# Where the attention scores stand in a pass: behind the conv blocks instead of between them, with the third pass's x on another queue and the first pass's bias on TensorE

## The chip, the cores and the metric

The kernel runs as one program on the 8 cores of one Trainium2 chip. Each core works on one of the 8 token streams and talks to no other core. The time of a run is the device time of the slowest core, in microseconds (us). Five engines of a core matter here: TensorE (PE) multiplies matrices, VectorE (DVE) and ScalarE (ACT) do the elementwise work, GpSimd (POOL) and SyncE (SP) issue most of the DMAs. Each engine runs its own list of instructions strictly in order, and semaphores tie the lists together.

## The reference

One layer of a streaming encoder over 8192 tokens per stream, with 16 meta tokens ahead of them and, on each core, a share of the sample rows:

```
xn = rms(h);  b, c, u, q, k, v = split(xn @ w_in)
y_conv = b * causal_conv3(c * u)                          # 512 channels
s = q @ k.T / 8 + rel_bias[head]                          # own chunk, two chunks back, 16 meta tokens
p = softmax(s with one sink per head);  y_attn = p @ v    # 8 heads, 2 kv heads
h = h + concat(rms(y_conv), rms(y_attn)) @ w_out
h = h + relu(rms(h) @ w_up)**2 @ w_down                   # 1024 -> 4096 -> 1024
y = rms(h)
```

## The kernel before

**Passes.** A stream is worked off in 17 passes. Pass 0 is narrow (16 meta tokens, 256 tokens, 64 sample rows), passes 1 to 15 have 512 tokens in 4 tiles of 128, and pass 16 has 256. Pass p does the in-projection and the attention of its own tokens and, interleaved with that on TensorE, the MLP of the tokens of pass p-1. A last stretch does the MLP of pass 16.

**What TensorE does in a pass.** The long steps ("mains") stand in one order: K, four q blocks and V; then the conv phase, twelve in-projection blocks of 8 matmuls each, as c, u, b for four channel blocks j; then the MLP as two halves, each with 16 `up` blocks (L792) and 8 `dn` blocks (L806). The in-projection matmuls are L566, V is L644. K of a pass comes first, so "K2" is the start of pass 2.

**The attention's short steps.** There are 16 in a full pass (4 tiles t with 4 head pairs j), and each runs through several engines. S writes the scores of two heads into one PSUM buffer SS, of which there is one (L696 over the window's keys, L697 over the meta keys). `mx` on VectorE adds the bias (L1137) and takes the row maximum (L1140). `ex` is the exponential on ScalarE (L975). `nr` on VectorE takes the reciprocal (L1149) and writes the normalized probabilities as Pm (L1155) and PP (L1157). S of the next pair waits until `nr` of the pair before has read SS. The probabilities are transposed (passes 0 and 1 by TensorE, L587; from pass 2 by a DMA transpose that SP issues, L1364), and PV and M multiply them with V (L724, L744). Z (L755) sums squares for a norm, and OC and OA (L766, L775) are the out-projection of the conv and the attention part. `hc` (L1175) and `ha` (L1183) on VectorE add these to the residual `s_xh`. The next norm, G (ACT L828 to L834, DVE L1063), is followed by a transposing DMA into `s_h1nT` (L1355), and that is what `up` reads.

**The conv phase on the other engines.** For each j VectorE multiplies c by u (`cu`, L1100 to L1112), does the taps (L1122) and multiplies by b (L1128). ScalarE writes y and its squares (`ycsq`, L968). TensorE sums the squares in four matmuls of one column (`zc`, L671).

**Who sets the order.** The class `Plan` writes every engine's list by hand. It walks through the mains with a clock of its own, `now`. Short steps are put in a list with due times (`later`), and one is taken off (`next_timed`) as soon as its due time is reached between two mains. Steps of the other engines are sorted by times that follow from TensorE's. `first` and `gap` set the due times of the 16 S of a pass, and `lag` those of PV and M.

**Weights and x.** At the start POOL's queue loads the in-projection and out-projection weights, and it casts the MLP weights in 16 pieces into DRAM scratch `w_s` (L1248). From there 16 pieces per pass are streamed into a ring of 4 slots, `s_ring` (L1261, also POOL). x of the passes from the third on (p of 2 and more) is loaded into one buffer, `s_stage`, by POOL (`XS`, L1271), normed (step A) and transposed by a DMA of SP (L1347). Step A of a sub-tile frees the stage for the next load.

**Bias tables.** In pass 0 TensorE builds the tables by a matmul. VectorE copies them to `bias`, and to BS for the sample rows (in the space of `s_hidT`, L1041), fills the masked parts (L1047, L1048), and `mx` of pass 0 adds them. PSUM for all but the scores and the small sums is taken from 4 rotating banks.

## Time and profile before

| | |
|---|---|
| median of 3 runs | 3036.5 us (3033.54 to 3109.84) |
| the profiled execution | 3034.57 us, span of its slowest core (core 2) 3033.0 us |
| spans of the 8 cores | 3010.6 to 3033.0 us |
| mean granted TensorE clock | 0.977 to 0.983 |
| busy on core 2 | PE 92%, DVE 59%, ACT 38%, POOL 9% |
| chain that ended last | PE 63%, DVE 16%, issue 7%, ACT 6%, DMA 6% |
| K of pass 0, 1, 2, 3 starts at | 22.5, 139.4, 324.05, 509.2 us |
| passes 3 to 15 (509.2 to 2812.1 us) | 173.7 to 181.9 us each |
| pass 16 starts, last matmul ends | 2812.1, 3017.4 us |

The span is the time from a core's first to its last instruction. The profiled execution's own time is 1.6 us longer than the span of its slowest core and 1.9 us below the median. All times of stretches below are of core 2.

### The profile page before, as it was taken

The numbers are of one execution on the slowest core, as the hardware profiler recorded it, in microseconds if no ns is written. First come the engines' busy times: TensorE is split into PE (matmuls) and PEld (weight loads), VectorE is DVE, ScalarE is ACT, GpSimd is POOL, SyncE is SP. The second block draws the span as 40 slices with busy tenths as digits, with TensorE's granted clock in tenths as the row PEclk, the third lists the DMA queues.
The fourth block names the chain that finished last, engine by engine and source line by source line (L and its number), as shares of the span: only waits on it lengthen the run. The fifth ranks groups of instructions, "written<-read, shape, count | busy, mean of one in ns | idle before, by whom it ended". The sixth has DMA issues, their size and how long they took to land.

```text
span 3033.0 us, 51792 instructions; the slowest of 8 cores (3010.6 to 3033.0 us)
## 1 busy us (share of the span) xinstructions
PE 2781.4 (92%) x15241; PEld 1288.2 (42%) x15525; DVE 1803.0 (59%) x3101; ACT 1165.8 (38%) x3035; POOL 264.8 (9%) x487
## 2 busy tenths in 40 slices
PE   5577899899999999999998999999999999999997
PEld 3344344344444434444443444434444444444544
DVE  5574474756656475665747566564756657474542
ACT  3452434434343343434334343433434343442322
POOL 2000001000000100001010000101000000100001
PEclk8698999999999999999999999999999999999999
DMA  9999566455565545555555556555555556545546
GB/s 172 118 152 199 146 166 190 108 161 148 159 159 147 190 127 153 154 153 166 148 188 128 147 161 153 165 139 184 142 146 163 153 167 167 182 105 150 161 148 221
DMA packets 358394, 476.78 MB, mean 157 GB/s; under 512 B 272760, under 2 KB 298976, under 8 KB 323312
## 3 DMA queue, kind: packets, MB, share of 16 engines
q0 software_dynamic: 90896, 403.70, 44.8%
q1 hardware_dynamic: 267232, 69.75, 15.2%
q8 instruction: 141, 2.31, 0.3%
q14 instruction: 125, 1.02, 0.1%
HBM read 399.32 MB, written 50.83 MB: 148 GB/s over the span
## 4 chain that ended last, share of the span: by engine, by line
PE 63%; DVE 16%; issue 7%; ACT 6%; DMA 6%; DVEq 1%; ACTq 0%; POOL 0%; another core or an unknown queue 0%; SPq 0%; POOLq 0%
PE p_bank L792 22%; PE p_bank L806 22%; PE p_bank L566 9%; ACT p_SS L975 3%; PE p_bank L766 3%; DVE s_stat L1140 3%; DVE p_SS L1137 3%; PE p_bank L775 2%; DVE s_tmp L1122 2%; DVE s_PP L1157 2%; DMA s_ring<-w_s 1%; DMA s_stage<-xp 1%; DMA s_PT<-s_PP 1%; DMA s_h1nT<-s_xb 1%; PE p_OO L724 1%
## 5 line engine op out<-in xcount | busy, mean ns | idle before, releaser
L792 PE MATMUL p_bank<-s_h1nT,s_ring 128*128 128x512 bf16 (+2 forms) x4247 | 935.4, 370 | 35.5 <-DVE s_xh L1175 12.5
L806 PE MATMUL p_bank<-s_ring,s_hidT 128*128 128x512 bf16 (+1 forms) x4077 | 920.7, 382 | 9.9 <-DMA s_ring<-w_s 2.2
L806 PEld LDWEIGHTS p_bank<-s_ring,s_hidT 128*128 128x128 bf16 (+1 forms) x4160 | 401.9, 99 | 481.6 <-issue 20.2
L792 PEld LDWEIGHTS p_bank<-s_h1nT,s_ring 128*128 128x128 bf16 x4352 | 406.3, 98 | 455.2 <-issue 31.0
L566 PE MATMUL p_bank<-s_xsT,s_WIN 128*128 128x512 bf16 (+2 forms) x2252 | 503.7, 375 | 16.3 <-DVE s_xh L1204 8.1
L1194 DVE TENSOR_TENSOR s_hidT<-s_rt 128x512 bf16<-128x512 f32 (+2 forms) x544 | 353.3, 660 | 245.7 <-ACT s_rt L1009 243.8
L975 ACT ACTIVATE p_SS<-p_SS,s_stat 128x273 f32<-128x273 f32 (+1 forms) x520 | 237.6, 457 | 640.8 <-DVE s_stat L1140 640.8
L1009 ACT ACTIVATE s_rt<-p_bank 128x512 f32<-128x512 f32 (+2 forms) x544 | 304.9, 575 | 430.8 <-PE p_bank L792 375.7
L566 PEld LDWEIGHTS p_bank<-s_xsT,s_WIN 128*128 128x128 bf16 x2312 | 220.2, 99 | 254.2 <-issue 26.3
L1261 POOL DMA_DIRECT2D s_ring<-w_s x272 | 144.0, 531 | 2098.2 <-PE p_bank L792 1305.1
L1204 DVE TENSOR_TENSOR s_xh<-p_bank,s_xh 128x512 f32<-128x512 f32 (+1 forms) x260 | 178.1, 685 | 181.9 <-PE p_bank L806 181.6
L828 ACT ACTIVATE s_xb<-s_xh 128x1024 bf16<-128x1024 f32 (+2 forms) x138 | 145.7, 1056 | 315.4 <-DVE s_xh L1204 222.4
L1137 DVE TENSOR_TENSOR p_SS<-p_SS,s_bias 128x546 f32<-128x546 f32 x252 | 183.8, 729 | 120.8 <-PE p_SS L697 119.8
L1140 DVE TENSOR_REDUCE s_stat<-p_SS 128x2 f32<-128x546 f32 (+1 forms) x260 | 188.8, 726 | 27.9 <-DVE p_SS L1137 1.4
L1149 DVE RECIPROCAL s_stat<-s_stat 128x2 f32<-128x2 f32 (+1 forms) x260 | 43.0, 165 | 246.3 <-ACT p_SS L975 244.0
L1157 DVE TENSOR_TENSOR s_PP<-p_SS,s_stat 128x512 bf16<-128x512 f32 (+1 forms) x260 | 177.0, 681 | 0.4 <-issue 0.4
L1063 DVE SCALAR_TENSOR_TENSOR s_xh<-s_xh,s_stat,s_gfin 128x1024 f32<-128x1024 f32 (+1 forms) x65 | 83.5, 1285 | 142.5 <-ACT s_stat L834 142.5
L696 PE MATMUL p_SS<-s_KT,s_qT 64*128 64x256 bf16 x512 | 74.1, 280 | 76.7 <-DVE s_PP L1157 75.4
L766 PE MATMUL p_bank<-s_WOUT,s_ycT 128*128 128x512 bf16 (+1 forms) x500 | 135.5, 388 | 1.8 <-issue 1.0
L775 PE MATMUL p_bank<-s_WOUT,s_yaT 128*128 128x512 bf16 (+1 forms) x505 | 135.2, 385 | 1.4
L1063 DVE SCALAR_TENSOR_TENSOR s_xb<-s_xh,s_stat,s_gmlp 128x1024 bf16<-128x1024 f32 (+1 forms) x65 | 83.2, 1280 | 74.5 <-ACT s_stat L834 74.4
L1183 DVE SCALAR_TENSOR_TENSOR s_xh<-p_bank,s_stat,s_xh 128x512 f32<-128x512 f32 x130 | 97.5, 750 | 15.1 <-PE p_bank L775 1.7
(132 smaller groups left out, 1791.0 us busy)
## 6 DMA issues: line engine op xcount, KB each, us to landing
s_ring<-w_s POOLq DMA_DIRECT2D x272, 1024.0 KB, 6.8
yp<-s_xh POOLq DMA_DIRECT2D x64, 512.0 KB, 6.7
s_stage<-xp POOLq DMA_DIRECT2D x58, 512.0 KB, 5.8
s_xh<-xp POOLq DMA_DIRECT2D x58, 512.0 KB, 7.4
w_s<-wup POOLq DMA_DIRECT2D x8, 1024.0 KB, 75.2
w_s<-wdn POOLq DMA_DIRECT2D x8, 1024.0 KB, 49.4
s_WIN<-win POOLq DMA_DIRECT2D x6, 768.0 KB, 40.0
s_PT<-s_PP SPq DMA_TRANSPOSE x232, 4.3
```

What stands on the lines that cost most here:

```text
L566: ins = e.matmul(out[:, 0:W], lhsT=WIN[:, piece, k, c:c + 128], rhs=xsT[:, k, 0:W], start=(k == 0), stop=(k == 7))
L766: ins = e.matmul(out[0:n, :], lhsT=ycT[:, k, t * 128:t * 128 + n], rhs=WOUT[:, k, half * 512:half * 512 + 512], start=(k == 0), stop=(k == 3))
L775: ins = e.matmul(out[0:n, :], lhsT=yaT[:, k, 0:n], rhs=WOUT[:, 4 + k, half * 512:half * 512 + 512], start=(k == 0), stop=(k == 3))
L792: ins = e.matmul(out[:, 0:T], lhsT=ring[n % 4][:, k, (f % 4) * 128:(f % 4) * 128 + 128], rhs=h1nT[:, k, 0:T], start=(k == 0), stop=(k == 7))
L806: ins = e.matmul(out[0:m, :], lhsT=hidT[:, f, s * 128:s * 128 + m], rhs=ring[(n + f // 8) % 4][:, f % 8, :], start=(f == 0), stop=(f == 15))
L975: e.activation(out=SS[0:r, h, 0:KW], in_=SS[0:r, h, 0:KW], func=AF.Exp, bias=acol(n, 0, h)[0:r, :], accum_out=acol(n, 1, h)[0:r, :]).then_inc(
L1009: e.activation(out=rt[n % 2][:, 0:T], in_=bank[bank_of["up", q, ph, f]][:, 0:T], func=AF.Relu).then_inc(*did("ru", (q, ph, f)))
L1137: e.tensor_tensor(out=SS[0:r, :, 0:KW], in0=SS[0:r, :, 0:KW], in1=table_[0:r, j:j + 5:4, 0:KW], op=ALU.add).then_inc(*did("sb", n))
L1140: e.tensor_reduce(out=acol(n, 0, 0, 2)[0:r, :], in_=SS[0:r, :, 0:KW], axis=AX.X, op=ALU.max, negate=True).then_inc(*did("mx", (p, t, j)))
L1157: e.tensor_tensor(out=PP[n % 2][0:r, :, :], in0=SS[0:r, :, 0:256], in1=inv.to_broadcast([r, 2, 256]), op=ALU.mult).then_inc(*did("nr", (p, ...
L1194: e.tensor_tensor(out=hidT[:, f, 0:T], in0=r, in1=r, op=ALU.mult).then_inc(*did("sq", (q, ph, f)))
L1204: e.tensor_tensor(out=xx, in0=bank[bank_of["dn", q, ph, half, s]][0:n, :], in1=xx, op=ALU.add).then_inc(*did("da", (q, ph, half, s)))
```

## The change

It has four parts. (1) In passes 1 to 16 the first S is due behind the last conv block (`ahead` sums every main that is no `up` or `dn`), the 16 S are spread over the rest of the pass (30 for 10 in `gap`), and `next_timed` keeps an S at least 4.3 us behind the end of the S before it. PV and M are due by the real end of S. The last stretch's clock is put 8 us ahead. (2) XS of pass 2 is issued by SP, with a semaphore of its own. (3) In pass 0 TensorE adds the bias to the scores in PSUM by a matmul with the identity (24 of them, 273 columns), the other two matmuls accumulate, and `mx` drops its addition there. (4) The four copies to BS go to ScalarE (`tables`) with 160 of 256 columns, and the fills of B0 and BS go to the start of VectorE's list.

```diff
@@ Plan.pe
+        if kind == "S":
+            self.scores = end
+            lag = (7.3, 10.3, 16.3)[min(key[0], 2)]
+            self.later(end + lag, 0.3, "PV", *key)
+            if key[2] == 3:
+                self.later(end + lag + 1.0, 0.3, "M", *key[:2])
         if kind == "T":
             self.put("dve", end, "T")
+            self.put("act", end, "T")
@@ next_timed
+        elif label[0] == "S" and self.now < self.scores + 4.3:
+            self.timed = [(max(a, self.scores + 4.3 + 0.1 * i) if k[0] == "S" else a, n, d, k)
+                          for i, (a, n, d, k) in enumerate([(at, _, dur, label)] + self.timed)]
+            self.timed.sort()
@@ lay
+            if p == self.NP:
+                self.now += 8.0
-                first = begin + sum(m[0] for m in mains[:6]) + 1.0
-                gap = max(5.0, (begin + length + 10.0 - 32.0 - first) / n) if p else 5.5
+                ahead = [m[0] for m in mains if m[1][0] not in ("up", "dn")] if p else [m[0] for m in mains[:6]]
+                first = begin + sum(ahead) + 1.0
+                gap = max(5.0, (begin + length + 30.0 - 32.0 - first) / n) if p else 5.5
-                    lag = 17.0 if p else 8.0
-                    self.later(at + lag, 0.3, "PV", p, t, j)
-                    if j == 3:
-                        self.later(at + lag + 1.0, 0.3, "M", p, t)
-                        self.put("pool", at - 13.0, "XS", p + 1, s)
+                        self.put("sp" if p == 1 else "pool", at - 13.0, "XS", p + 1, s)
@@ S (TensorE)
+                last = p > 0
+                if n == 0:
+                    e.wait_ge(*on("bias"))
-                        ins = e.matmul(SS[:, h, 256:KW], lhsT=qq, rhs=KM[rows, 0:17], start=True, stop=True)
+                        ins = e.matmul(SS[:, h, 256:KW], lhsT=qq, rhs=KM[rows, 0:17], start=last, stop=last,
+                                       skip_group_check=True)
+                    if p == 0:
+                        r = plan.rows(p, t)
+                        table_ = (B0, bias, BS)[t]
+                        ins = e.matmul(SS[0:r, h, 0:KW], lhsT=ident[0:r, 0:r], rhs=table_[0:r, j + 4 * h, 0:KW], start=False,
+                                       stop=True, skip_group_check=True)
@@ ScalarE
+            def tables():
+                e.wait_ge(*on("neg"))
+                for c in range(4):
+                    e.wait_ge(*on("bm", 4 + c))
+                    src = bank[bank_of["biass", c]][0:64, :].rearrange("p (h c) -> p h c", h=2)
+                    e.activation(out=BS[0:64, 2 * c:2 * c + 2, 0:160], in_=src[:, :, 0:160], func=AF.Copy).then_inc(
+                        *did("bt", c))
@@ tables (VectorE): the four copies to BS and two fills leave
-                for c in range(4):
-                    e.wait_ge(*on("bm", 4 + c))
-                    src = bank[bank_of["biass", c]][0:64, :].rearrange("p (h c) -> p h c", h=2)
-                    e.tensor_copy(out=BS[0:64, 2 * c:2 * c + 2, 0:256], in_=src).then_inc(*did("bs", 4 + c))
-                e.memset(B0[:, :, 0:128], NEG)
-                e.memset(BS[0:64, :, 160:256], NEG)
@@ mx (VectorE)
-                e.tensor_tensor(out=SS[0:r, :, 0:KW], in0=SS[0:r, :, 0:KW], in1=table_[0:r, j:j + 5:4, 0:KW],
-                                op=ALU.add).then_inc(*did("sb", n))
-                e.wait_ge(*on("sb", n))
+                if p:
+                    e.tensor_tensor(out=SS[0:r, :, 0:KW], in0=SS[0:r, :, 0:KW], in1=bias[0:r, j:j + 5:4, 0:KW],
+                                    op=ALU.add).then_inc(*did("sb", n))
+                    e.wait_ge(*on("sb", n))
@@ SyncE
+            def XS(p, s):
+                if s == 0:
+                    e.wait_ge(*on("ov", (0, 2)))
+                else:
+                    e.wait_ge(*on("xn", (p, s - 1)))
+                e.dma_start(out=stage[:], in_=x_rows(p, s)).then_inc(*did("xs2", (p, s), 16))
```

The first place is TensorE in the conv phase of a steady pass (pass 8). A row is a line of the code, its operation and tiles, and how many stand in a row. Before, a stretch inside the conv phase up to the first `zc`:

```order
L566 MATMUL p_bank<-s_xsT,s_WIN 128x512 x32
L696 MATMUL p_SS<-s_KT,s_qT 128x256
L697 MATMUL p_SS<-s_KM,s_qT 128x17
L696 MATMUL p_SS<-s_KT,s_qT 128x256
L697 MATMUL p_SS<-s_KM,s_qT 128x17
L566 MATMUL p_bank<-s_xsT,s_WIN 128x512 x8
L671 MATMUL p_ZZ<-s_ones,s_ycsq 128x1 x4
```

and after, from V on (L656; L578 is the in-projection, L683 `zc`, L814 `up`, L711 and L713 the scores):

```order
L656 MATMUL p_bank<-s_WIN,s_xsT 128x128 x32
L578 MATMUL p_bank<-s_xsT,s_WIN 128x512 x56
L683 MATMUL p_ZZ<-s_ones,s_ycsq 128x1 x4
L578 MATMUL p_bank<-s_xsT,s_WIN 128x512 x24
L683 MATMUL p_ZZ<-s_ones,s_ycsq 128x1 x4
L578 MATMUL p_bank<-s_xsT,s_WIN 128x512 x16
L814 MATMUL p_bank<-s_h1nT,s_ring 128x512 x8
L683 MATMUL p_ZZ<-s_ones,s_ycsq 128x1 x4
L711 MATMUL p_SS<-s_KT,s_qT 128x256
```

No S is left among the conv blocks; the first one stands behind the first `up` block.

The second place is VectorE at the same spot. Before, the work of one j with the softmax of one S in it:

```order
L1106 TENSOR_TENSOR s_uc<-p_bank,s_uc 128x512
L1112 COPY s_ctx<-s_uc 128x2
L1137 TENSOR_TENSOR p_SS<-p_SS,s_bias 128x2x273
L1140 TENSOR_REDUCE s_stat<-p_SS 128x2
L1149 RECIPROCAL s_stat<-s_stat 128x2
L1155 TENSOR_TENSOR s_Pm<-p_SS,s_stat 128x2x16
L1157 TENSOR_TENSOR s_PP<-p_SS,s_stat 128x512
L1122 SCALAR_TENSOR_TENSOR s_tmp<-s_uc,s_convw,s_tmp 128x512 x2
L1128 TENSOR_TENSOR s_tmp<-p_bank,s_tmp 128x512
```

and after, one j (L1126 to L1138 are `cu`, L1148 the taps, L1154 the product with b) and the next one's start:

```order
L1126 COPY s_uc<-s_ctx 128x2
L1132 TENSOR_TENSOR s_uc<-p_bank,s_uc 128x512
L1138 COPY s_ctx<-s_uc 128x2
L1148 SCALAR_TENSOR_TENSOR s_tmp<-s_uc,s_convw,s_tmp 128x512 x2
L1154 TENSOR_TENSOR s_tmp<-p_bank,s_tmp 128x512
L1126 COPY s_uc<-s_ctx 128x2
```

The five softmax operations are gone from between `cu` and the taps.

The third place is TensorE at the end of pass 16, where the last stretch begins with `up` of the 256 tokens. Before:

```order
L755 MATMUL p_ZZ<-s_ones,s_sq 128x1 x4
L806 MATMUL p_bank<-s_ring,s_hidT 128x512 x16
L766 MATMUL p_bank<-s_WOUT,s_ycT 128x512 x4
L775 MATMUL p_bank<-s_WOUT,s_yaT 128x512 x4
L766 MATMUL p_bank<-s_WOUT,s_ycT 128x512 x4
L775 MATMUL p_bank<-s_WOUT,s_yaT 128x512 x4
L806 MATMUL p_bank<-s_ring,s_hidT 128x512 x112
L792 MATMUL p_bank<-s_h1nT,s_ring 128x256 x128
```

and after (L777 is Z, L828 `dn`, L788 and L797 the out-projection):

```order
L777 MATMUL p_ZZ<-s_ones,s_sq 128x1 x4
L828 MATMUL p_bank<-s_ring,s_hidT 128x512 x16
L788 MATMUL p_bank<-s_WOUT,s_ycT 128x512 x4
L797 MATMUL p_bank<-s_WOUT,s_yaT 128x512 x4
L788 MATMUL p_bank<-s_WOUT,s_ycT 128x512 x4
L797 MATMUL p_bank<-s_WOUT,s_yaT 128x512 x4
L814 MATMUL p_bank<-s_h1nT,s_ring 128x256 x128
```

The 112 `dn` matmuls that stood between the last out-projection and the first `up` of the last stretch now stand ahead of the out-projection.

## Rows read from the trace of the kernel before

**Rows 1.** The page: granted TensorE clock and DMA share, tenths, in 40 slices

```profile
PEclk8698999999999999999999999999999999999999
DMA  9999566455565545555555556555555556545546
```

**Rows 2.** Waits of PE, 509.2 to 2812.1 us: total us, times, longest

```profile
PE p_ZZ L671 <- ACT s_ycsq L968: 35.7, 38, 1.6
PE p_SS L696 <- DVE s_PP L1157: 32.4, 31, 1.7
PE p_bank L792 <- DVE s_xh L1175: 11.6, 13, 0.9
PE p_bank L792 <- issue: 7.5, 26, 0.6
```

**Rows 3.** Timeline of DVE in a conv phase: start, us, instruction, idle ahead

```profile
1420.64 0.73 DVE L1137 TENSOR_TENSOR p_SS<-p_SS,s_bias 128x546 f32<-128x546 f32 x1
...
1423.45 0.17 DVE L1149 RECIPROCAL s_stat<-s_stat 128x2 f32<-128x2 f32 x1 [1.25 <-ACT p_SS L975]
...
1423.83 0.68 DVE L1157 TENSOR_TENSOR s_PP<-p_SS,s_stat 128x512 bf16<-128x512 f32 x1
1424.43 1.60 DVE L1122 SCALAR_TENSOR_TENSOR s_tmp<-s_uc,s_convw,s_tmp 128x512 f32<-128x512 f32 x2
1426.20 0.69 DVE L1128 TENSOR_TENSOR s_tmp<-p_bank,s_tmp 128x512 f32<-128x512 f32 x1 [0.17 <-DVE s_tmp L1122]
...
1427.84 0.73 DVE L1137 TENSOR_TENSOR p_SS<-p_SS,s_bias 128x546 f32<-128x546 f32 x1
```

**Rows 4.** Timeline of PE in the same pass

```profile
1428.53 0.24 PE L671 MATMUL p_ZZ<-s_ones,s_ycsq 128*128 128x1 bf16 x4 [1.28 <-ACT s_ycsq L968]
...
1436.41 1.89 PE L792 MATMUL p_bank<-s_h1nT,s_ring 128*128 128x512 bf16 x8 [0.45 <-issue]
...
1447.87 0.29 PE L696 MATMUL p_SS<-s_KT,s_qT 64*128 64x256 bf16 x2 [0.62 <-DVE s_PP L1157]
```

**Rows 5.** Timeline of DVE in pass 0

```profile
33.35 2.47 DVE L1041 CAST s_hidT<-p_bank 64x512 bf16<-64x512 f32 x4
...
36.78 0.91 DVE L1047 MEMSET s_hidT<- 128x1024 bf16 x1 [0.19 <-DVE s_hidT L1046]
...
41.03 0.73 DVE L1137 TENSOR_TENSOR p_SS<-p_SS,s_hidT 128x546 f32<-128x546 f32 x1 [0.24 <-DVE s_hidT L1058]
```

**Rows 6.** Timeline of PE in passes 1 and 2

```profile
249.51 0.40 PE L696 MATMUL p_SS<-s_KT,s_qT 64*128 64x256 bf16 x2 [10.13 <-DVE s_PP L1157]
...
292.44 10.61 PE L792 MATMUL p_bank<-s_h1nT,s_ring 128*128 128x320 bf16 x64 [5.87 <-DMA s_ring<-w_s]
...
324.05 1.04 PE L566 MATMUL p_bank<-s_xsT,s_WIN 128*128 128x512 bf16 x4
```

**Rows 7.** Tiles s_stage and s_xh: x loads of POOL and SP, issue to landing

```profile
L1271 POOL DMA_DIRECT2D s_stage<-xp x1: 676/676/676, 131.8 to 131.8; - x1
...
DMA to landing us min/median/max: 62.8/62.8/62.8
...
L1316 SPq DMA_DIRECT2D s_xh<-xp x4: 1543/1738/1885, 23.8 to 29.2; - x4
...
DMA to landing us min/median/max: 21.0/21.2/21.5
```

**Rows 8.** Timeline of DVE and PE: G behind an out-projection, first `up` of the last stretch

```profile
133.53 0.74 DVE L1183 SCALAR_TENSOR_TENSOR s_xh<-p_bank,s_stat,s_xh 64x512 f32<-64x512 f32 x1
136.26 1.28 DVE L1063 SCALAR_TENSOR_TENSOR s_xb<-s_xh,s_stat,s_gmlp 64x1024 bf16<-64x1024 f32 x1 [1.99 <-ACT s_stat L834]
...
2954.64 1.58 PE L792 MATMUL p_bank<-s_h1nT,s_ring 128*128 128x256 bf16 x13
```

**Rows 9.** Tile s_h1nT, 2400 to 2640 us: transposes of SP, issue to landing

```profile
L1355 SPq DMA_TRANSPOSE s_h1nT<-s_xb x8: 1231/1232/1502, 2434.9 to 2617.3; - x8
...
DMA to landing us min/median/max: 3.0/3.2/4.1
```

More of the change, by code:

```diff
@@ L100, in __init__ @@
         self.timed = []
+        self.scores = 0.0
         self.slot_free = {}
@@ L488, in x_src @@
                 return xh[p][s], x_event(p, s)
-            return stage, ("xs", (p, s))
+            return stage, ("xs2" if p == 2 else "xs", (p, s))
         def q0(p, t):
@@ L578, in tables @@
                 for c in range(4):
-                    out = take(("biass", c), ("bs", 4 + c))
+                    out = take(("biass", c), ("bt", c))
                     e.matmul(out[0:64, :], lhsT=mir[:, 128:192], rhs=Hrev[:, 2 * c:2 * c + 2, :], start=True,
@@ L690, in S @@
                             e.matmul(out[:, 0:256], lhsT=qT[rows, j, c0:c0 + 32], rhs=KTs[rows, s, :], start=True,
-                                     stop=True)
-                            ins = e.matmul(out[:, 256:KW], lhsT=qT[rows, j, c0:c0 + 32], rhs=KMs[rows, s, 0:17],
-                                           start=True, stop=True)
+                                     stop=False, skip_group_check=True)
+                            e.matmul(out[:, 256:KW], lhsT=qT[rows, j, c0:c0 + 32], rhs=KMs[rows, s, 0:17],
+                                     start=False, stop=False, skip_group_check=True)
                     else:
                         qq = qT[rows, j, q0(p, t):q0(p, t) + 128]
-                        e.matmul(SS[:, h, 0:256], lhsT=qq, rhs=KT[rows, t * 128:t * 128 + 256], start=True, stop=True)
-                        ins = e.matmul(SS[:, h, 256:KW], lhsT=qq, rhs=KM[rows, 0:17], start=True, stop=True)
+                        e.matmul(SS[:, h, 0:256], lhsT=qq, rhs=KT[rows, t * 128:t * 128 + 256], start=True, stop=last,
+                                 skip_group_check=True)
+                        ins = e.matmul(SS[:, h, 256:KW], lhsT=qq, rhs=KM[rows, 0:17], start=last, stop=last,
+                                       skip_group_check=True)
+                    if p == 0:
[3 more added lines that the diff above has]
+                                       stop=True, skip_group_check=True)
                     ins.then_inc(*did("sc", (p, t, j, h)))
@@ L1010, in ru @@
                     *did("ru", (q, ph, f)))
-            go = dict(A=A, G=G_, J=J, K=K, q=q, V=V, kv=kv, cc=cc, ct=ct, cy=cy, ex=ex, oq=oq, r2=r2, ru=ru, XT=XT, HT=HT, CT=CT,
+            go = dict(A=A, G=G_, J=J, K=K, q=q, V=V, kv=kv, cc=cc, ct=ct, cy=cy, ex=ex, oq=oq, r2=r2, ru=ru, T=tables, XT=XT, HT=HT, CT=CT,
                       TP=TP)
@@ L1037, in tables @@
                     e.tensor_copy(out=bias[:, 2 * c:2 * c + 2, 0:256], in_=src).then_inc(*did("bs", c))
-                for c in range(4):
-                    e.wait_ge(*on("bm", 4 + c))
-                    src = bank[bank_of["biass", c]][0:64, :].rearrange("p (h c) -> p h c", h=2)
-                    e.tensor_copy(out=BS[0:64, 2 * c:2 * c + 2, 0:256], in_=src).then_inc(*did("bs", 4 + c))
-                e.wait_ge(*on("bs", 7))
+                e.wait_ge(*on("bs", 3))
+                e.wait_ge(*on("bt", 3))
                 e.wait_ge(*on("t15"))
@@ L1133, in mx @@
                 r = plan.rows(p, t)
-                table_ = B0 if (p, t) == (0, 0) else BS if (p, t) == (0, 2) else bias
                 for h in range(2):
                     e.wait_ge(*on("sc", (p, t, j, h)))
-                e.tensor_tensor(out=SS[0:r, :, 0:KW], in0=SS[0:r, :, 0:KW], in1=table_[0:r, j:j + 5:4, 0:KW],
-                                op=ALU.add).then_inc(*did("sb", n))
-                e.wait_ge(*on("sb", n))
+                if p:
+                    e.tensor_tensor(out=SS[0:r, :, 0:KW], in0=SS[0:r, :, 0:KW], in1=bias[0:r, j:j + 5:4, 0:KW],
+                                    op=ALU.add).then_inc(*did("sb", n))
+                    e.wait_ge(*on("sb", n))
                 e.tensor_reduce(out=acol(n, 0, 0, 2)[0:r, :], in_=SS[0:r, :, 0:KW], axis=AX.X, op=ALU.max,
@@ L1209, in dve_program @@
             e.tensor_copy(out=gvb, in_=bank[bank_of["gv"]][0:8, 0:GLEN + 1]).then_inc(*did("gvb"))
+            e.memset(B0[:, :, 0:128], NEG)
+            e.memset(BS[0:64, :, 160:256], NEG).then_inc(*did("neg"))
             e.wait_ge(*on("gmix"))
@@ L1266, in XS @@
                 n = plan.norm_subs(p)[s][2]
-                if (p, s) == (2, 0):
-                    e.wait_ge(*on("ov", (0, 2)))
-                else:
-                    e.wait_ge(*on("xn", (p, s - 1) if s else (p - 1, plan.tiles(p - 1) - 1)))
+                e.wait_ge(*on("xn", (p, s - 1) if s else (p - 1, plan.tiles(p - 1) - 1)))
                 e.dma_start(out=stage[0:n, :], in_=x_rows(p, s)).then_inc(*did("xs", (p, s), 16))
@@ L1375, in sp_program @@
             init()
-            go = dict(A=A, G=G_, kv=kv, pt=pt, pm=pm)
+            go = dict(A=A, G=G_, kv=kv, pt=pt, pm=pm, XS=XS)
             cache()
```

## The prediction

> **What bounds the kernel now.** I read the page's shares first: TensorE is busy 92% of the span, and the granted clock stands at 9 tenths or more in all slices behind the first four [rows 1]. So a steady pass can only get shorter by what TensorE waits there. The second view is the list of TensorE's waits over passes 3 to 15 [rows 2], 2303 us and 13 equal passes. Its first four lines are worth 87 us: 35.7 us for the squares of the conv output (`zc`, 38 times, so three in each pass), 32.4 us of S waiting for `nr` of the pair before, 11.6 us of `up` behind an out-projection waiting for `hc`, and 7.5 us of `up` where the profile names no releaser. The third is the timeline of VectorE in one conv phase [rows 3], which tells why. One softmax and one conv block form a serial chain: the bias addition starts at 1420.64, the next one at 1427.84, so a cycle is 7.20 us, and 1.25 us of it VectorE sits idle until ScalarE's exponential is done. TensorE's share of that cycle is three blocks of eight matmuls, at most 3 x 1.89 = 5.7 us [rows 4]. VectorE's chain is the longer one, and TensorE pays 1.28 us at the next `zc` [rows 4]. The fourth is the start: pass 1 takes 184.7 us and pass 2 185.1 us, with the DMA engines busy all the time up to about 300 us [rows 1].
>
> **Part 1, steady passes.** *Conv phase.* In the new order no S stands between the conv blocks. Taking the softmax out of VectorE's cycle takes out what lies between 1420.64 and the end of PP at 1423.83 + 0.68 = 1424.51, that is 3.87 us; 3.33 us are left, well under TensorE's 5.7. So VectorE and ScalarE keep up, and the `zc` waits go: -35.7 us. The `up` wait without a releaser stands right behind this chain (0.45 us at 1436.41) [rows 4] and I let most of it go with it: -6.
>
> *Scores.* Sixteen S now share the MLP part of the pass. From one S to the next SS is held for the matmuls and the same 3.87 us, together some 4.4. The planner spaces the S far wider on average: 16 in about 140 us. An S waits only where VectorE, in order, is in the middle of something else: `sq` of the MLP, a norm of 1.28 us, `ha`. Such a wait is seen before too, 0.62 us at 1447.87 [rows 4]. Bounds: all of the 32.4 us goes; or every second of the 16 S waits 0.62 us, which is 5.0 us a pass, 64 in all, 32 more than now. The waits before came where two S stood as close as SS allows, and the new rule of 4.3 us removes most such pairs; I leave about one wait of 1.1 us a pass: -17.
>
> *Out-projection.* Behind most OC and OA groups `dn` now follows instead of `up`, and it needs no bank until its 16 matmuls later; 11.6 us are there, bounds 0 and -11.6, taken -8.
>
> Sum over passes 3 to 15: -35.7 - 6 - 17 - 8 = **-67**, ends -36 + 32 and -87.
>
> *Pass 2* has the same waits as a steady pass (67 / 13 = 5) and stretches at its start, since it is 8 us longer than the 177 us of the mean steady pass. Taken -9, ends -5 and -13.
>
> *End.* Before, 112 `dn` matmuls stood between the last out-projection and the first `up` of the last stretch, which reads that projection's norm and started at 2954.64 without a wait [rows 8]. Now `up` stands right behind. The chain that the `dn` covered lies bare: from `ha` to the end of G 133.53 to 136.26 + 1.28, 4.0 us [rows 8], with the transpose 3.0 to 4.1 us [rows 9], and then TensorE starts from rest. After an idle stretch its instructions ran longer: S took 0.40 us behind 10.13 us of idle and 0.29 elsewhere [rows 4, 6]. That is 7 to 8 us bare and 0 to 5 us of slower matmuls: **+10**, ends +7 and +13. The 8 us in the planner's clock move other engines' steps of that stretch to match; they cost nothing themselves.
>
> **Parts 3 and 4, pass 0.** VectorE's table work loses one set of copies (2.47 us) and two fills (0.91 us and a smaller one), so some 3.4 to 4 us [rows 5]; the fills are now at the list's start, where VectorE waits for the weights anyway. ScalarE's copies stand where it waits as well. Each of the 12 S loses the addition, 0.73 us and the step to the next operation, together about 0.8: 10 us on a serial S to S chain. The 24 bias matmuls put back about 0.1 us each, 2.4. The new wait of the first S for `bias` holds TensorE's in-projection behind it for what VectorE waited before. In all -11 for pass 0, ends -6 and -18. Whether this reaches the end depends on the next part.
>
> **Part 2 and what pass 1 waits for.** POOL's queue holds the weight casts, then the ring's pieces and between them x of pass 2. One such load of 512 KB issued at 131.8 landed 62.8 us later, behind casts; the same size issued by SP at 23.8 to 29.2 landed after 21.0 to 21.5, while the engines were as busy [rows 7]. So by SP x comes some 40 us sooner, step A no longer holds VectorE, and the stall of 10.13 us [rows 6] goes. What is late next is the weights: at 292.44 `up` starts behind 5.87 us of wait for a piece of the ring, and from there to K2 at 324.05 there are 31.6 us of matmuls [rows 6]. The pieces follow each other in the queue, so pass 0's gain doesn't bring them sooner; four loads of x that leave the queue may, by 0 to 12 us. And behind that piece the new order has more: 32 out-projection matmuls of 0.24 us, 7 pairs of S, 36 PV and 34 transposes of at most 128 columns, by the matmul rows about 15 us. K2 then comes 15 - 12 = 3 to 15 us later; with part of the added work done while the piece is waited for I take **+6**, ends 0 and +15. Pass 0's -11 is swallowed.
>
> Here a rule of the Trainium skill speaks against the change: "DMA: Bandwidth & Descriptors", section "Issuing engines are not separate DMA queues", says that DMAs of the scalar, sync and gpsimd engines run on the same 16 DMA engines and interleave, so that another issuer saves only the issue time. The times from issue to landing in this trace differ threefold by queue, which the rule does not speak of; for the total of bytes ahead of the piece it would hold, and then the +15 end is right and the sum below 9 us higher.
>
> The sum against the profiled execution: 3034.6 - 67 - 9 + 10 + 6 = 2974.6; its median is 1.9 above, so 2976. A difference of 2% (61 us, to 2976) is about what a measurement of this kernel can tell from no change, and the forecast stands right on it.
>
> **The rivals.** *(a) S waits as much as before.* It moves to a part where VectorE has 32 `sq` of 0.7 us and the norms, and rows 4 show a wait there. Then only `zc` and `up` behind it go, and little of `hc`: -36 - 3 instead of -67, with pass 2 at -7: 3036.5 - 39 - 7 + 16 = **3007**. Against it: the S stand wider apart than what SS allows.
>
> *(b) The start gains.* If the pieces come sooner because POOL's engine itself, which also waits for the stage to come free before each load, no longer holds casts and pieces back, K2 follows pass 0's -11 and the stall's -10, less the moved work's overlap: -16 for +6: **2954**. For it: POOL is in order, and each XS in its list waited for step A of the sub-tile before. Against it: the DMA engines show no slack in these slices [rows 1].
>
> *(c) The weights come no sooner.* K2 at +15 and a bare chain of 13 at the end: 2976 + 9 + 3 = **2988**. By the rule of the Trainium skill cited above this case is the likelier one.
>
> *(d) Slower.* Sixteen S in the MLP part, each waiting for VectorE between `sq` and `da`. The 13 passes have 208 S; the gain without them is 67 - 17 = 50 us and what S lost before is 32, so the steady passes are slower than before from a mean wait of 82 / 208 = 0.39 us on, and by 2% from 0.69. At 0.9 us, half as long again as the row of 0.62, with start and end (-9 + 10 + 6) it would be 3036.5 - 50 - 32 + 187 + 7 = **3148**. Against it: only 31 of 208 S wait now, though half of them already stand in the MLP part.
>
> That the change doesn't do what it says is excluded by the order: S is gone from the conv phase in every pass from 1 on.
>
> **How the numbers follow.** Forecast 0.45 (own range 2957 to 2995), (a) 0.22, (b) 0.20, (c) 0.08, (d) 0.05. The range reaches into (b) and over (a), 2943 to 3014, and leaves out the long side of (d) and the ends of (a) and (b). Faster by over 2%: half of the forecast's own range and nearly all of (b), 0.42. Within 2%: the other half, (a) and (c), 0.53. Slower: (d), 0.05.
>
> **What the profile after would show.** In passes 3 to 15 TensorE's wait at `zc` is under 3 us in all and a pass takes about 172 us. VectorE's conv cycle equals TensorE's blocks. S still waits some 15 us in all. x of pass 2 lands within 25 us of its issue, and the wait of 10.13 us is gone, but K2 lies at 324 to 339 with a wait for the ring ahead of it. Before the last `up` there is an idle stretch of 7 to 8 us and a lower clock behind it. In pass 0 one S follows another after about 6.6 us or less. I am wrong if S costs over 32 us in the steady passes, or if K2 lies below 318.

## The result and the profile after

The changed kernel takes 2999.7 us (median of four runs, 2994.7 to 3001.6), the kernel before 3033.5 (median of three): a ratio of 0.989, interval 0.986 to 0.992. A fourth execution of the kernel before took 3109.8 us, 2.8% above its fastest, and is left out, as such slow ones are in all medians and ratios below. The change is 34 us faster, less than the 2% that I called the bound. The prediction had said 2976 with a range of 2943 to 3014. The profiled execution took 3001.1 us; its slowest core is core 5 with a span of 2999.6 us, and the rows below are of that core.

The stages show where it went. The table gives the median of the 8 cores in the two profiled executions; a pass starts with its first in-projection matmul.

| us, median of 8 cores | before | after | difference | forecast |
|---|---|---|---|---|
| K1, start of pass 1 | 139.8 | 132.3 | -7.5 | -11 |
| landing of the eleventh piece of the ring | 290.0 | 295.0 | +5 | 0 to -12 |
| K2, start of pass 2 | 322.4 | 343.5 | +21 | +6 |
| pass 2 | 180.9 | 172.9 | -8 | -9 |
| passes 3 to 15 | 2297.5 | 2242.7 | -55 | -67 |
| pass 16 and the last stretch, on TensorE | 205.2 | 213.2 | +8 | +10 |
| span | 3021.9 | 2989.8 | -32 | -60 |

**The steady passes.** The view is TensorE's waits over passes 3 to 15 of the changed kernel, as [rows 2] of before (total us, times, longest):

```profile
PE p_bank L828 <- DVE s_hidT L1220: 15.7, 15, 1.4
PE p_SS L711 <- DVE s_PP L1183: 13.0, 23, 1.2
PE p_bank L814 <- DVE s_xh L1201: 6.5, 13, 0.8
PE p_bank L797 <- DVE s_xh L1230: 5.7, 12, 0.7
PE p_ZZ L777 <- ACT s_sq L1016: 4.7, 13, 0.4
PE p_OO L746 <- DMA s_PT<-s_PP: 1.7, 3, 0.8
```

The 35.7 us at `zc` have no line any more, nor has `up` without a releaser. S waits 13.0 us instead of 32.4, and `up` behind `hc` 6.5 instead of 11.6. But three lines are new or grown: `dn` waits for `sq`, VectorE's squares of the MLP (15.7, before 0.4 in all), the out-projection for `da`, VectorE's addition of a `dn` block to the residual (5.7; before, `da` had held the next K for 3.0), and Z for ScalarE's squares (4.7), 26 us together. They come with the way the sixteen softmax chains are spread over the MLP part: a run below with a closer spread has nearly none of them.

VectorE in a conv phase, as [rows 3]; the line numbers of the changed kernel are L1126 to L1138 for `cu`, L1148 for the taps, L1154 for the product:

```profile
1409.22 0.69 DVE L1132 TENSOR_TENSOR s_uc<-p_bank,s_uc 128x512 f32<-128x512 f32 x1 [0.77 <-PE p_bank L578]
...
1410.89 1.61 DVE L1148 SCALAR_TENSOR_TENSOR s_tmp<-s_uc,s_convw,s_tmp 128x512 f32<-128x512 f32 x2 [0.70 <-ACT s_tmp L985]
...
1414.50 0.69 DVE L1132 TENSOR_TENSOR s_uc<-p_bank,s_uc 128x512 f32<-128x512 f32 x1 [0.77 <-PE p_bank L578]
```

and TensorE beside it, as [rows 4]:

```profile
1407.12 0.24 PE L683 MATMUL p_ZZ<-s_ones,s_ycsq 128*128 128x1 bf16 x4
1407.22 5.34 PE L578 MATMUL p_bank<-s_xsT,s_WIN 128*128 128x512 bf16 x24
1412.40 0.24 PE L683 MATMUL p_ZZ<-s_ones,s_ycsq 128*128 128x1 bf16 x4
```

The cycle of VectorE is now 5.28 us (1409.22 to 1414.50), that of TensorE too (1407.12 to 1412.40), and it is VectorE that waits for TensorE's matmuls (0.77 us). `zc` has no idle time ahead of it.

**The start.** TensorE's waits in pass 1 of the changed kernel (133.4 to 345.5 us), the two largest:

```profile
PE p_bank L828 <- DMA s_ring<-w_s: 36.8, 4, 14.1
PE p_bank L814 <- DMA s_ring<-w_s: 9.9, 2, 7.6
```

Before there was one such wait of 5.87 us [rows 6] between long waits for VectorE. Now the weights are waited for six times. The longest of these places (another, at 257.13, has 13.99 us) and the one before the last stretch of the pass, in TensorE's timeline:

```profile
213.91 3.57 PE L828 MATMUL p_bank<-s_ring,s_hidT 128*128 128x512 bf16 x8 [14.12 <-DMA s_ring<-w_s]
...
296.47 3.74 PE L814 MATMUL p_bank<-s_h1nT,s_ring 128*128 128x320 bf16 x14 [2.26 <-DMA s_ring<-w_s]
```

Eight `dn` matmuls take 3.57 us behind the idle stretch; eight matmuls of the same columns took 1.89 in [rows 4]. The window from 200 to 250 us shows the granted clock of that stretch (length, busy us of PE, PEld, DVE, ACT, POOL; clock, DMA share, GB/s):

```profile
200.00:250.00 50.00, 20.49 (x89) 8.19 (x89) 9.00 (x16) 6.16 (x19) 4.24 (x6) 0.68 1.08 164
```

0.68 is a mixture of the 1.2 and the 2.4 GHz level, and the DMA engines are busy without a break (share 1.08). From 296.47 to K2 at 345.5 there are 49 us; [rows 6] had 31.6 from 292.44 to 324.05. The loads of x by SP, as [rows 7]:

```profile
L1389 SPq DMA_DIRECT2D s_stage<-xp x4: 342/352/358, 121.4 to 272.6; - x4
...
DMA to landing us min/median/max: 9.9/12.0/15.4
```

x lands after 9.9 to 15.4 us. The 62.8 us of [rows 7] are those of the first of POOL's four loads alone; the other three of the kernel before:

```profile
L1271 POOL DMA_DIRECT2D s_stage<-xp x3: 539/539/539, 199.2 to 248.9; - x3
...
DMA to landing us min/median/max: 12.2/17.2/24.1
```

So from SP the first load takes 50 us less (12.6 for 62.8) and the other three little less (9.9 to 15.4 for 12.2 to 24.1). What TensorE waits for in pass 1 is the ring, and not x.

**Pass 0.** VectorE, as [rows 5]:

```profile
35.06 0.43 DVE L1073 COPY s_hidT<-s_bias 128x1024 bf16<-128x1024 bf16 x1 [1.29 <-ACT s_hidT L894]
...
39.72 0.73 DVE L1166 TENSOR_REDUCE s_stat<-p_SS 128x2 f32<-128x546 f32 x1 [1.66 <-PE p_SS L718]
```

The first row maximum starts at 39.72 instead of 41.87 (0.84 behind the addition at 41.03 [rows 5]). VectorE now waits 1.29 us for ScalarE's copies and 1.66 for the bias matmul, so part of what was taken off it came back as waits. In the median of the 8 cores the first of the 12 row maxima starts 2.6 us sooner (40.6 for 43.2), and from the first to the last it is 73.6 us for 79.1.

**The end**, as [rows 8]: the last out-projection and the first `up` of the last stretch.

```profile
2906.48 1.03 PE L797 MATMUL p_bank<-s_WOUT,s_yaT 128*128 128x512 bf16 x4
2917.88 7.33 PE L814 MATMUL p_bank<-s_h1nT,s_ring 128*128 128x256 bf16 x50 [10.37 <-DMA s_h1nT<-s_xb]
```

The norm chain lies bare, with 10.37 us of idle TensorE. VectorE still does the final norm of another tile (1.28 us at 2907.64) ahead of the last `ha`, and from the issue of the transpose at 2912.95 to `up` it is 4.9 us.

### The profile page after: what moved, and what is told of

The parts are those of the page before. It is cut to its first block, busy times and chain, and to the rows that moved or that the text cites. A ratio compares the mean times of both kernels' runs of the same rounds, so it can differ in the third digit from the quotient of the medians.

```text
span 2999.6 us, 52103 instructions; the slowest of 8 cores (2980.8 to 2999.6 us)
## 1 busy us (share of the span) xinstructions
PE 2805.4 (94%) x15549; PEld 1293.2 (43%) x15549; DVE 1793.4 (60%) x3085; ACT 1165.1 (39%) x3039; POOL 261.6 (9%) x483
## 4 chain that ended last, share of the span: by engine, by line
PE 71%; DVE 10%; ACT 7%; issue 5%; DMA 4%; another core or an unknown queue 1%; DVEq 0%; ACTq 0%; POOL 0%; SPq 0%; POOLq 0%
PE p_bank L828 28%; PE p_bank L814 17%; PE p_bank L578 15%; PE p_bank L797 3%; PE p_bank L788 3%; ACT s_rt L1040 3%; ACT p_SS L1006 2%; DMA s_ring<-w_s 2%; DVE s_hidT L1220 2%; DVE s_stat L1166 2%; DVE p_SS L1163 2%; DMA s_WIN<-win 1%; PE p_OO L746 1%; PE p_SS L711 1%; ACT s_xb L850 1%
## 5 line engine op out<-in xcount | busy, mean ns | idle before, releaser
L828 PE MATMUL p_bank<-s_ring,s_hidT 128*128 128x512 bf16 (+1 forms) x4160 | 950.5, 384 | 56.6 <-DMA s_ring<-w_s 36.8
L814 PE MATMUL p_bank<-s_h1nT,s_ring 128*128 128x512 bf16 (+2 forms) x4352 | 948.2, 371 | 28.5 <-DMA s_h1nT<-s_xb 10.4
L828 PEld LDWEIGHTS p_bank<-s_ring,s_hidT 128*128 128x128 bf16 (+1 forms) x4160 | 400.6, 99 | 539.2 <-issue 100.3
L814 PEld LDWEIGHTS p_bank<-s_h1nT,s_ring 128*128 128x128 bf16 x4352 | 408.3, 99 | 459.9 <-issue 32.7
L578 PE MATMUL p_bank<-s_xsT,s_WIN 128*128 128x512 bf16 (+2 forms) x2312 | 488.4, 370 | 6.1 <-DMA s_WIN<-win 4.1
L1220 DVE TENSOR_TENSOR s_hidT<-s_rt 128x512 bf16<-128x512 f32 (+2 forms) x544 | 345.9, 659 | 97.4 <-ACT s_rt L1040 95.8
L578 PEld LDWEIGHTS p_bank<-s_xsT,s_WIN 128*128 128x128 bf16 x2312 | 223.5, 98 | 246.9 <-issue 9.5
L1183 DVE TENSOR_TENSOR s_PP<-p_SS,s_stat 128x512 bf16<-128x512 f32 (+1 forms) x260 | 177.1, 681 | 0.8 <-issue 0.8
L797 PE MATMUL p_bank<-s_WOUT,s_yaT 128*128 128x512 bf16 (+1 forms) x520 | 136.0, 384 | 7.6 <-DVE s_xh L1230 6.2
L788 PE MATMUL p_bank<-s_WOUT,s_ycT 128*128 128x512 bf16 (+1 forms) x520 | 136.9, 387 | 3.0 <-ACT s_rt L1040 1.9
L1148 DVE SCALAR_TENSOR_TENSOR s_tmp<-s_uc,s_convw,s_tmp 128x512 f32<-128x512 f32 (+2 forms) x144 | 99.5, 695 | 52.3 <-ACT s_tmp L985 45.1
```

The costliest lines, as they stand in the source:

```text
L578: ins = e.matmul(out[:, 0:W], lhsT=WIN[:, piece, k, c:c + 128], rhs=xsT[:, k, 0:W], start=(k == 0), stop=(k == 7))
L788: ins = e.matmul(out[0:n, :], lhsT=ycT[:, k, t * 128:t * 128 + n], rhs=WOUT[:, k, half * 512:half * 512 + 512], start=(k == 0), stop=(k == 3))
L797: ins = e.matmul(out[0:n, :], lhsT=yaT[:, k, 0:n], rhs=WOUT[:, 4 + k, half * 512:half * 512 + 512], start=(k == 0), stop=(k == 3))
L814: ins = e.matmul(out[:, 0:T], lhsT=ring[n % 4][:, k, (f % 4) * 128:(f % 4) * 128 + 128], rhs=h1nT[:, k, 0:T], start=(k == 0), stop=(k == 7))
L828: ins = e.matmul(out[0:m, :], lhsT=hidT[:, f, s * 128:s * 128 + m], rhs=ring[(n + f // 8) % 4][:, f % 8, :], start=(f == 0), stop=(f == 15))
L1183: e.tensor_tensor(out=PP[n % 2][0:r, :, :], in0=SS[0:r, :, 0:256], in1=inv.to_broadcast([r, 2, 256]), op=ALU.mult).then_inc(*did("nr", (p, ...
```

## The experiments

All expectations stand as they were written ahead of the runs. For each run the medians over the 8 cores of its profiled execution are in one table behind the last experiment. The first four runs shared a chip, as did the next four and the last three, so small differences between groups are not read. The changed kernel itself was profiled apart from all three groups.

**Scores of pass 1 early.** One planner rule for pass 1 is put back:

```diff
-                ahead = [m[0] for m in mains if m[1][0] not in ("up", "dn")] if p else [m[0] for m in mains[:6]]
+                early = p in (0, 1)
+                ahead = [m[0] for m in mains if m[1][0] not in ("up", "dn")] if not early else [m[0] for m in mains[:6]]
-                gap = max(5.0, (begin + length + 30.0 - 32.0 - first) / n) if p else 5.5
+                gap = max(5.0, (begin + length + (10.0 if early else 30.0) - 32.0 - first) / n) if p else 5.5
```

> The changed kernel with only pass 1's scores put back to their old place (due from the end of V on, spread as before); everything else as changed. Theory: pass 1 got longer because its attention now stands behind ring pieces whose arrival the DMA engines fix; the piece that landed at 296.2 us lands at 292 to 298 again, but only some 32 us of matmuls are left behind it instead of 49, so pass 2 starts at 323 to 330 us instead of 345.5 and the run gets 16 to 22 us shorter than the changed kernel's 3000, to about 2980. Rival 1 (the loads of x on SP's queue take the engines from the weights): the pieces stay late and pass 2 still starts at 340 or later; the time stays within 5 us of 3000. Rival 2 (the lower granted clock of pass 1 costs the time, not the order): K2 at 335 to 345.

Measured: ratio 0.983 (0.979 to 0.988) to the kernel before, the shortest runs 2977 us. K2 is 321.9 us for 343.5, as the theory has it. TensorE's two largest waits of pass 1 in this run:

```profile
PE p_bank L829 <- DMA s_ring<-w_s: 23.3, 3, 13.2
PE p_bank L815 <- DMA s_ring<-w_s: 12.0, 1, 12.0
```

It still waits for the weights. The eleventh piece lands 9 us sooner than in the changed kernel, and from there to K2 it is 35.5 us instead of 48.5. The attention is done before the late pieces come, and not behind them. Against the next run, on the same chip and with late scores in pass 1, the piece lands at the same time (286.4 and 287.0) and K2 is 15 us sooner (321.9 for 337.2): that is what the order alone is worth.

**Scores of pass 16 early.** The same edit with `p in (0, self.NP - 1)`.

> The changed kernel with only pass 16's scores put back to their old place. Theory: the 10.4 us that the first up block of the last stretch waits for the transposed norm goes, since dn blocks stand again between the last out-projection and it, and the granted clock stays up: 10 to 13 us less than the changed kernel, about 2988. Rival (the longer end comes from the weights of the last stretch, which are streamed no faster): the wait turns into one for the ring, and the time stays within 4 us of 3000.

Measured: ratio 0.986 (0.980 to 0.992). Pass 16 and the last stretch take 205.4 us for 213.2, the value of before. TensorE's largest wait from 2770 us on:

```profile
PE p_bank L829 <- DMA s_ring<-w_s: 3.0, 2, 2.5
```

The line of 10.4 us for `s_h1nT` is gone. The loss at the end was the bare norm chain. Its 8 us are less than the 10 to 13 that were expected, and not all of them come back each time: the runs on this chip that keep the late end (pass 1 early, x by POOL) take 210.1 and 209.4 us with the same wait of 10 us, 4 to 5 us more than this run. Their granted clock in this stretch was 0.98 in the median of the cores, that of the changed kernel's profiled execution 0.96.

**Both.** `p in (0, 1, self.NP - 1)`.

> Both of the other two edits: scores of pass 1 and of pass 16 at their old places, those of passes 2 to 15 behind the conv blocks. Theory: the two losses are independent and add: 26 to 35 us less than the changed kernel, about 2968, 2.2% below the kernel before. Rival: one of them is given back later and it is no better than the better of the two.

Measured: K2 322.5 and end 206.4 us, so both losses are taken back, and the median core's span is 25 us below that of the changed kernel. Two of its runs count, 2974 and 2980 us, too few for an interval. They are about 23 us below the changed kernel and not the 26 to 35 of the theory, and against the 2978 of pass 1 alone the gain at the end can't be told apart in the time; the median core of these two runs is 3.5 us shorter (2964.6 for 2968.1).

**x of pass 2 by POOL again.**

```diff
-                        self.put("sp" if p == 1 else "pool", at - 13.0, "XS", p + 1, s)
+                        self.put("pool", at - 13.0, "XS", p + 1, s)
```

> The changed kernel with x of pass 2 loaded by POOL's queue again (the second part undone). Theory (the DMA engines fix when the ring's pieces arrive, whoever issues x): the pieces land within 5 us of the changed kernel's times, but x lands 60 us after its issue and the ring's pieces queue behind loads that wait for the stage, so pass 2 starts no sooner than 345 and up to 12 us later; total 3000 to 3012. Rival (SP's loads push the weights back): the piece that landed at 296.2 lands 5 to 12 us sooner, and the time falls to 2988 to 2995.

Measured: 2986.9 us, ratio 0.986 (0.983 to 0.990), K2 334.8, the piece at 281.4. The theory said K2 no sooner than 345; it fell, and what came is the rival's and a little more: the piece 14 us sooner than in the changed kernel for 5 to 12. But the run on the same chip with SP's loads and the same pass 1 (scores of pass 16 early) has the piece at 287.0 and K2 at 337.2, so the differences to a run beside it are 6 and 2 us.

**Pass 0's part alone.** The kernel before with the bias on TensorE and the copies on ScalarE:

```diff
+                    if p == 0:
+                        ...
+                        ins = e.matmul(SS[0:r, h, 0:KW], lhsT=ident[0:r, 0:r], rhs=table_[0:r, j + 4 * h, 0:KW], start=False,
```

> The kernel before with only the work of pass 0 changed (bias by TensorE, table copies by ScalarE); scores, PV and M at their old places in every pass, x of pass 2 by POOL. Theory (the start is set by the transfers of the weights, not by pass 0): pass 1 starts 7 to 11 us sooner, at 129 to 133 us, pass 2 starts within 5 us of the kernel before (about 322 in the middle of the 8 cores), and the time is within 0.3% of it. Rival (pass 0's gain carries through): pass 2 starts 7 to 11 us sooner and the time is 0.2 to 0.4% shorter.

Measured: ratio 1.001 (0.998 to 1.004). K1 is 133.6 us, 6 sooner, and K2 is 309.0, 13 sooner than in the kernel before. The time agrees with the theory, K2 with the rival. In this profiled execution core 5 took 2312 us for passes 3 to 15, 15 more than the median core, and set its span of 3034.7; the span of the median core fell by 12 us. The other executions show less: over the seven of each kernel that count, on the same chip, the median core takes 3014.1 us for 3017.9, 4 us less, and the profiled one is the shortest of its seven. So the 13 us at K2 are those of one execution, and the rival isn't shown by it.

**The steady passes alone.** The kernel before with the first part in passes 2 to 15 only:

```diff
+                full = 2 <= p < self.NP - 1
+                ahead = [m[0] for m in mains if m[1][0] not in ("up", "dn")] if full else [m[0] for m in mains[:6]]
...
+                gap = max(5.0, (begin + length + (30.0 if full else 10.0) - 32.0 - first) / n) if p else 5.5
```

> The kernel before with only the order of passes 2 to 15 changed as in the first part; passes 0, 1 and 16, x of pass 2 and the bias of pass 0 as before. Theory (the whole gain is in these passes): passes 3 to 15 take 2243 us in all for 2297, pass 2 takes 173 for 182, pass 2 starts at about 322 and the end takes 205 us, as before: 60 to 64 us less than the kernel before, ratio 0.979 to 0.981, the same as the version with both early places. Rival (the other parts carry some of it): under 50 us, ratio over 0.984.

Measured: ratio 0.982 (0.975 to 0.988), passes 3 to 15 2243.5 us, K2 321.0, end 205.3. This is the theory's size, though the interval reaches over the rival's 0.984; the median core over these runs is 2958.7 us for 3017.9, 59 us less. The first part, in the passes where it pays, gives more than the whole change; the parts for pass 0 and for x add nothing that these runs can tell. No run parts the new place of S from the new due times of PV and M and the 4.3 us, which this one has too.

**More bytes ahead of the weights.** Two casts are issued twice, the second time into scratch that nobody reads:

```diff
+                if i in (6, 7):
+                    e.dma_start(out=w_x[i - 6], in_=src.rearrange("(k p) c -> p k c", p=128)).then_inc(*did("cx%d" % i, None, 16))
```

> The changed kernel with two of the sixteen weight casts issued a second time into scratch that nobody reads, 2 x 1 MB more written on POOL's queue and nothing else. Theory (the pieces come as fast as the DMA engines pass the bytes ahead of them): a cast and the ring's piece behind it land some 10 to 20 us apart in this stretch, so pass 2 starts 15 to 30 us later than in the changed kernel (343 us in the middle of the cores), at 358 to 373. Rival (pass 1 is long because TensorE's order and its waits for VectorE are, and the queue has slack): the start of pass 2 moves by under 6 us.

Measured: one run, 3017.8 us. The eleventh piece lands at 307.9 for 295.0 and K2 is 358.1 for 343.5: 13 and 15 us later, the low end of the theory's 15 to 30, and far from the rival's 6. Beside the runs with scores of pass 16 early (287.0 and 337.2) and with a spread of 20 (288.1 and 338.3), whose pass 1 has late scores too, it is 20 us later in both. Bytes that nobody needs delay pass 2: the transfers set the start.

**Spread of 20.** On top of the early scores of pass 1, one number for passes 2 to 16:

```diff
-                gap = max(5.0, (begin + length + (10.0 if early else 30.0) - 32.0 - first) / n) if p else 5.5
+                gap = max(5.0, (begin + length + (10.0 if early else 20.0) - 32.0 - first) / n) if p else 5.5
```

> The changed kernel with pass 1's scores at their old place, and the scores of passes 2 to 16 behind the conv blocks but spread over 10 us less of the pass (20 for 30 in the spread). Theory: in pass 16 the last out-projection moves ahead of one or two more groups of dn blocks, which cover part of the bare norm chain: passes 16 and last take 206 to 210 us for 213; passes 3 to 15 stay at 172 to 173 us each. Total within 3 us of the version with both early places. Rival: closer S wait for VectorE and each pass gets 1 us or more longer, 13 us in all.

Measured: 2928.3 us, ratio 0.966 (0.963 to 0.969). The end is 201.1 us, better than the 206 to 210 expected. The steady passes, which were to stay by the theory and to grow by the rival, fell from 2242 to 2202.7 us, 3 us a pass: both were wrong. All lines of TensorE's waits over passes 3 to 15 of this run:

```profile
PE p_SS L712 <- DVE s_PP L1184: 17.3, 49, 1.8
PE p_bank L829 <- DVE s_hidT L1221: 3.6, 10, 0.9
```

S waits 4 us more than in the changed kernel, and 12 of the 15.7 us at `dn` and all of the waits at `hc`, `da`, Z and the transposes are gone: 21 us of listed waits instead of 47. The other 13 of the 40 us are not waits. They are in TensorE's busy time, which in the median of the 8 cores is 2179.1 us for 2192.0 over these passes, with the same number of matmuls. On core 5 the `up` blocks take 752.1 us for 758.7 and the `dn` blocks 746.1 for 752.2, while a single matmul has 379 to 381 ns in both: the records, whose ends the profile models, overlap more.

**Spread of 10.** The same number, 10.0 for 20.0.

> The version with pass 1's scores early and the spread of 20, now with a spread of 10 for passes 2 to 16. Theory (what costs in the steady pass is attention that reaches the last dn blocks and the turn of the pass, and S only has to stay clear of VectorE's longest runs): closer S gains nothing more: passes 3 to 15 stay within 1 us each of 169.5 us, 2195 to 2215 in all, and the end at 200 to 203 us. Rival (the closer the better): another 2 to 3 us a pass, 2165 to 2180 in all.

Measured: 2932.0 us, ratio 0.968 (0.966 to 0.970), passes 3 to 15 2204.7 us. Closer still gains nothing, as the theory said; the end, 204.2 us, is just above its 200 to 203.

**Spread of 20, the only edit to the changed kernel.**

```diff
-                gap = max(5.0, (begin + length + 30.0 - 32.0 - first) / n) if p else 5.5
+                gap = max(5.0, (begin + length + 20.0 - 32.0 - first) / n) if p else 5.5
```

> The changed kernel with one number changed: spread 20 for 30 in all passes from 1 on; pass 1's scores stay behind its conv blocks. Theory: passes 3 to 15 take 2203 us as in the version with early scores in pass 1, the end 201 us, and pass 2 starts at 335 to 345 us as in the changed kernel: about 2942 to 2950, ratio 0.970 to 0.974. Rival (the gain of that version came from pass 1): passes 3 to 15 stay at 2243 us.

Measured: 2949.1 us, ratio 0.973 (0.971 to 0.975), passes 3 to 15 2208.1, end 203.8, K2 338.3. One number of the planner is worth 50 us of the changed kernel's 3000, and the late K2 stays, as the theory has it.

**Spread of 20 with x by POOL.** The version with early scores in pass 1, and the edit of the fourth run.

> The version with pass 1's scores early and a spread of 20, with x of pass 2 back on POOL's queue. Theory, changed by the runs so far (SP's loads of x go ahead of the weights and the piece that TensorE waits for lands some 10 us later): that piece lands at 275 to 286 us for 279 to 293, pass 2 starts at about 310 for 322 in the middle of the cores, and the time falls by 8 to 14 us to 2914 to 2920. Rival (the queue makes no difference and the runs differ by chance): pass 2 starts within 4 us of 322.

Measured: 2943.7 us, ratio 0.972 (0.970 to 0.974). K2 is 332.3, 8 us later than with SP in the run with a spread of 10 on the same chip (324.1), and the piece lands at 295.8 for 287.3. With late scores POOL's queue had looked better by 2 us at K2, with early scores SP's is by 8. The theory that SP's loads push the weights back fell.

| median of 8 cores, us | K1 | piece 11 | K2 | pass 2 | passes 3 to 15 | end |
|---|---|---|---|---|---|---|
| scores of pass 1 early | 129.6 | 286.4 | 321.9 | 175.1 | 2241.8 | 210.1 |
| scores of pass 16 early | 131.3 | 287.0 | 337.2 | 172.9 | 2242.8 | 205.4 |
| both | 129.2 | 286.0 | 322.5 | 175.3 | 2243.7 | 206.4 |
| x by POOL | 130.5 | 281.4 | 334.8 | 172.9 | 2245.1 | 209.4 |
| pass 0 alone | 133.6 | 277.8 | 309.0 | 180.9 | 2297.0 | 206.1 |
| steady passes alone | 140.1 | 288.4 | 321.0 | 177.1 | 2243.5 | 205.3 |
| more bytes | 130.1 | 307.9 | 358.1 | 172.9 | 2245.1 | 209.7 |
| pass 1 early, spread 20 | 129.9 | 286.4 | 322.5 | 171.7 | 2202.7 | 201.1 |
| pass 1 early, spread 10 | 128.7 | 287.3 | 324.1 | 171.8 | 2204.7 | 204.2 |
| changed, spread 20 | 129.6 | 288.1 | 338.3 | 170.2 | 2208.1 | 203.8 |
| pass 1 early, spread 20, x by POOL | 129.1 | 295.8 | 332.3 | 171.8 | 2207.3 | 202.9 |

## Why the prediction was right in its direction and 24 us off

**The conv phase** was right in mechanism and size. VectorE's chain without the softmax is shorter than TensorE's three blocks, and the `zc` waits of 35.7 us and the `up` waits behind them went to nothing. The run that changes only passes 2 to 15 shows that the first part alone carries the gain.

**Scores**: -17 was forecast at S, and -19 came (32.4 to 13.0). What the step left out is who else waits when VectorE is busier in the MLP part. I asked only when S would wait, and not when `dn` waits for `sq`, the out-projection for `da` and Z for ScalarE. The four terms of the forecast came to -35.7 - 7.5 - 19.4 - 5.1 = -68, as forecast, and these three lines put 26 us back. All listed waits together fell by 43 us in the median of the 8 cores (91.1 to 47.7). The rest of the 55 is not in the waits, and no term of the sum had it: 9.5 us are in TensorE's busy time (2201.5 to 2192.0 for the same matmuls; on core 5 the in-projection's went from 401.0 to 388.7), 2 in gaps too short for the lists. The three lines are not the price of the move as such: with a spread of 20 they are nearly gone and the stage gains 95 us, more than the far end of my bounds (87).

**K2** was the term that failed: +6 with ends of 0 and +15 was forecast, +21 came. The step has two halves. The work behind the late piece was right: 15 us more were forecast, and 48.5 - 32.4 = 16 came. The piece itself was taken to land up to 12 us sooner because x left its queue, with part of the added work done during the wait; it landed 5 us later. In the two other runs with late scores in pass 1, x by SP and no bytes added it lands at 287.0 and 288.1 us, and K2 is 337.2 and 338.3: some 15 of the 21 us are the order, the other 5 or 6 came with the late piece of this one execution. That x is loaded by SP doesn't make fewer bytes, as rival (c) has it. The working also took the 62.8 us of the first load for all four; the other three had taken 12.2 to 24.1, so little else could come sooner. The Trainium skill says in "DMA: Bandwidth & Descriptors", section "Issuing engines are not separate DMA queues", that starting DMAs from several engines saves only the time it takes to start them, since all run on the same 16 DMA engines. For the weights this trace agrees: the piece came at 295.0 us and before at 290.0. The rule doesn't cover the 50 us by which the first x came sooner, nor the 6 us one way and 8 the other by which the piece moved in the two runs with POOL's loads, each against its neighbour on the same chip. Those scores of pass 1 that stood ahead of the late pieces had been free, since TensorE waited for weights anyway; put back there, K2 is 322 again.

**Pass 0** gained 7.5 of the 11 us that were forecast in the two executions compared; in the nine runs with the same pass 0, K1 is 128.7 to 131.3, 8.5 to 11 us sooner. The chain of the 12 S was to give 10 less 2.4 us and gave 5.5, with one S every 6.7 us (73.6 / 11). That pass 0's gain is swallowed by the weights holds for the changed kernel. Alone, pass 0's part moved K2 by 13 us in one execution, which would be the mechanism of rival (b), and the median core by 4 us over seven: not enough to show it.

**The end** was right in mechanism: +10 forecast, +8 measured, by the wait that was named, and gone when `dn` blocks cover the chain again. The wait was longer than thought (10.37 us for 7 to 8), its cost smaller: 4 to 5 us between runs on one chip, below the near end of +7.

**The sum** by what was measured is -55 - 8 + 8 + 21 = -34 against -60: 15 of the 26 us are at K2 and 12 in the steady passes, and pass 2 and the end give 1 back. **The rivals**: (a) fell, S waits 13 us and not 32. (b) and (d) fell for the time. Of (c) the condition came true, the weights came no sooner, and its 2988 would have been nearer; the steady passes make the rest. It had been given 0.08, although the prediction itself called its case the likelier one. 2999.7 lies outside the forecast's own range (2957 to 2995) and inside the wide one, which reached over rival (a)'s 3007. Rival (a) did not come, so it is partly luck that the time fell inside.

**What stays open**: why the eleventh piece lands anywhere between 278 and 296 us, with the issuer of x helping in one order and hurting in another. The amount of bytes doesn't tell: by that landing a core's DMA engines had moved 45 to 46.5 MB in all these runs (medians), and they were busy from 130 us on in all (shares of 1.0 to 1.1). It is their rate that differs: from 130 us to the landing 154 GB/s on core 5 of the changed kernel, 162 on core 2 of the kernel before. Open is also why TensorE's matmuls take less busy time with a spread of 20.

## What to carry to other kernels

Work that is taken out of a stage where an engine is the bound should be asked about in the stage that receives it: list every wait of the bounding engine on the engine that gets the work, and not only the wait of the moved step. Where a stretch waits for transfers, work that stands in it was free here, so a reordering that pays in the steady loop should leave such stretches at the start and the end alone. And a planner's spread is worth a scan: one number here was worth more than the change, 2928 us with it and with pass 1 left alone.
